# First four tiles of a hybrid decoder layer projected weight block by weight block, on eight Trainium2 cores

## Chip, cores and metric

The kernel runs on all 8 cores of one Trainium2 chip. Every core does the same program on its own part of the batch, and the cores exchange nothing. The metric is the device time in microseconds of the slowest core. Two runs of the kernel before gave a median of 718.2 us (717.8 and 718.59).

## What is computed

One inference step of a hybrid layer, cut to what matters:

```python
cond = silu(c) @ w_ada + b_ada;  shift, scale, gate = split(cond, 3)
h = x * (1 + scale) + shift
z = h @ w_in            # q_a 512, k_a 128, v_a 128, g_a 512, q_r, k_r, v_r, g_r 512 each
o_a = window_attention(q_a, k_a, v_a, sinks)           # 8 q heads, 2 kv heads, window 128
o_r, S = retention(rotary(q_r), rotary(k_r) * rs, v_r) # 4 heads of 128, state S from chunk to chunk
y = concat(o_a * silu(g_a), groupnorm(o_r) * gn_w * silu(g_r)) @ w_out
x = LayerNorm(alpha * x + gate * y)
```

A core has two sequences of 2048 rows (x_prompt) and 16 short ones of 8 rows with caches and states (x_sample). Outputs are the new x and the new windows and states.

## The kernel before

The work is cut into 33 units `u` of 128 rows: 16 tiles of the first sequence, the sample unit `SM` (u = 16), 16 tiles of the second. Four tiles form a group of 512 rows whose x, transposed, is loaded into `xT`, modulated by ScalarE (`modulate`, one call for half or all of a group) into `hT`, and used twice: `project_T` makes q and k of the attention for the whole group (five chunks, spread over slots by the table `TSLOT`), and `project` makes, tile by tile, the blocks `qr`, `kr`, `vr`, `ga`, `gr` of 512 columns (8 matmuls of 128x512 each) and `va` of 128 columns.

Each engine's program is written out by hand, in order, and the engines meet by semaphores: `t_` is counted up by TensorE, `a_` by ScalarE, `v_` by VectorE, `p_` by GpSimd, `d_` by DMAs. TensorE's slot u does the score matrix of tile u (L375), its state product (L469), its attention scores, and, between those, the six projections of tile u + 1, then the output projection of tile u - 1 (L359) and the attention sum of tile u. VectorE's slot u begins with `retention_weights` (L909) and holds `silu_gates` of tile u, the window limit, the state update, the group statistics, `rotate_cos` and `rotate_sin` of tile u + 1 (L800 to L808), then `gate_out`, `attention_finish` (from L883), `residual` and `row_stats` (to L874).

PSUM has 8 banks: 0 and 1 for qr and kr, 2 and 3 for ga and gr and later for the output projection, 4 and 5 for scores, 6 for retention, 7 for vr and the state.

Ahead of slot 0 there is a prologue. GpSimd issues in one queue four blocks of w_ada (for shift and scale), the eight blocks of w_in in the order `q ka qr kr vr ga gr va`, half of w_out, and then, into the buffers `sld` and `cch`, the two blocks of w_ada that make the gate (L1092). SyncE issues in its own queue cT, biases, x of group 0, some small constants (`smalls`, `identb`, `lims`, `esink`, `maskR`), the rotation tables of tiles 0 and 1 (128 rows of 1 KB each), and, once `gr` is in, the table of tile 2, the other half of w_out and `gbc` (the gate's bias). In the prologue TensorE makes shift and scale (L432), the five chunks of group 0, and all projections of tile 0. The gate columns are computed in slot 1 (`gate_columns`, L410), VectorE adds the bias to them (L992 to L994), and the first output projection waits for that. The transposes of the gated result (`turn_mixed`, L1179, mixT<-mixed) and the load of x of the second group (`load_xT(1)`) are on SyncE's queue.

```python
                if u == 1:                        # TensorE, slot 1
                    e.wait_ge(v_sg, at(u))
                    gate_columns()
...
        e.wait_ge(t_cond, 4)                      # GpSimd, prologue
        for g in range(4, 6):
            e.dma_start(out=stage[g - 2], in_=wada[g]).then_inc(d_wa[g], 16)
```

## Time and profile before

| what | value |
|---|---|
| median of the runs | 718.2 us |
| the profiled execution, its time | 720.56 us |
| its slowest core, first to last instruction | 719.0 us (core 2) |
| the other cores | 712.1 to 717.9 us |
| TensorE busy | 610.3 us, 85% |
| VectorE busy | 521.8 us, 73% |
| ScalarE, GpSimd busy | 346.0 us, 335.9 us |

All times below are of core 2, in us from the span's start. The profiled execution took 1.6 us more than its slowest core's span, and 2.4 us more than the median of the runs. In the first 110 us the core's DMA engines are busy almost without a break and TensorE only in part; from slot 3 on TensorE is busy for about nine tenths of the time.

### The profile page before, as it was taken

The page shows a single profiled execution, that of the slowest core. Times are in us where ns is not written, and L with a number is a line of the kernel's source. Part 1 is how long each engine was busy: PE and PEld are TensorE (multiplying, and loading weights), DVE is VectorE, ACT ScalarE, POOL GpSimd, SP SyncE. Part 2 cuts the span into 40 slices and gives each one's busy share as a digit, 9 for nine tenths or more (in the row PEclk, how much of TensorE's full clock was granted, in tenths as well). Part 3 has the DMA queues.
Part 4 walks back from the last instruction along what each step waited for, and adds up shares of the span by engine and source line. Part 5 has one row for each costly group of instructions (what it writes and reads, how often), then busy time and mean ns, then how long its engine had stood idle before and what let it go on. Part 6 is the DMA issues. An engine that isn't in the chain of part 4 may idle for free.

```text
span 719.0 us, 13960 instructions; the slowest of 8 cores (712.1 to 719.0 us)
## 1 busy us (share of the span) xinstructions
PE 610.3 (85%) x4109; PEld 307.5 (43%) x4180; DVE 521.8 (73%) x1409; ACT 346.0 (48%) x561; POOL 335.9 (47%) x220
## 2 busy tenths in 40 slices
PE   0145686899999999998998799899999999999963
PEld 0122243444545554454454444454544554454431
DVE  1001166966987998889995559876988998899986
ACT  0031143746654664544556454645744665455441
POOL 4001022553644665455666016544555564556654
PEclk9999898999999999999999979999999999999996
DMA  8999997694565244436727857653273223223222
GB/s 156 193 179 171 174 220 180 175 237 90 147 147 95 82 125 81 95 86 164 203 86 189 247 165 211 162 155 81 64 229 96 82 82 82 81 82 83 75 81 103
DMA packets 67562, 97.68 MB, mean 136 GB/s; under 512 B 44032, under 2 KB 49408, under 8 KB 64928
## 3 DMA queue, kind: packets, MB, share of 16 engines
q1 hardware_dynamic: 60688, 81.58, 41.5%
q0 software_dynamic: 6800, 15.21, 13.9%
q8 instruction: 35, 0.57, 0.4%
q14 instruction: 39, 0.32, 0.2%
HBM read 79.99 MB, written 24.38 MB: 145 GB/s over the span
## 4 chain that ended last, share of the span: by engine, by line
PE 58%; DVE 11%; another core or an unknown queue 10%; issue 7%; DMA 5%; ACT 4%; POOL 2%; SPq 1%; DVEq 1%; POOLq 0%; ACTq 0%
PE ps L312 29%; PE ps L359 11%; PE ps L329 7%; DMA xt<-wout 4%; PE ps L385 2%; PE ps L347 2%; ACT hT L619 1%; DMA xT_s<-srT 1%; PE ps L469 1%; ACT qaT L634 1%; POOL ot L1044 1%; DVE mixed L890 1%; DVE rA L800 1%; PE ps L420 1%
## 5 line engine op out<-in xcount | busy, mean ns | idle before, releaser
L359 PE MATMUL ps<-wog,mixT 128*128 128x512 bf16 x525 | 123.6, 389 | 7.7 <-DVE gS L994 5.5
L1044 POOL TENSOR_TENSOR ot<-ot,lnw_bc 128x1024 f32<-128x1024 f32 x32 | 75.1, 2347 | 117.4 <-ACT ot L680 112.1
L1065 POOL TENSOR_TENSOR qkr<-rA,rB 128x1024 bf16<-128x1024 f32 x33 | 83.2, 2521 | 33.8 <-DVE rB L808 29.2
L359 PEld LDWEIGHTS ps<-wog,mixT 128*128 128x128 bf16 x528 | 52.4, 100 | 72.7 <-issue 14.1
L1052 POOL TENSOR_TENSOR scr<-scr,smalls_s 128x1 f32<-128x1 f32 x33 | 20.4, 618 | 127.4 <-DVE scr L871 127.4
L1046 POOL TENSOR_TENSOR ot<-ot,lnb_bc 128x1024 f32<-128x1024 f32 x32 | 75.7, 2365 | 5.2 <-DVE scr L830 0.4
L909 DVE TENSOR_TENSOR Pr<-ps,maskR_s 128x512 bf16<-128x512 f32 x33 | 22.8, 692 | 71.2 <-PE ps L375 71.2
L672 ACT ACTIVATE mixed<-rc,scr 128x128 bf16<-128x128 f32 x132 | 42.2, 390 | 64.4 <-POOL scr L1058 64.4
L312 PE MATMUL ps<-wsb_vr,hT 128*128 128x512 bf16 x261 | 65.4, 394 | 5.0 <-DMA wsb_vr<-w_vr 4.7
L312 PE MATMUL ps<-wsb_gr,hT 128*128 128x512 bf16 x261 | 64.5, 391 | 3.6 <-DMA wsb_gr<-w_gr 3.2
L312 PE MATMUL ps<-wsb_ga,hT 128*128 128x512 bf16 x250 | 60.9, 386 | 4.7 <-DMA wsb_ga<-w_ga 3.2
L619 ACT ACTIVATE hT<-xT_s,condT 128x512 bf16<-128x512 f32 x64 | 46.3, 799 | 36.2 <-DVE condT L950 36.2
L312 PE MATMUL ps<-wsb_kr,hT 128*128 128x512 bf16 x251 | 59.9, 379 | 2.9 <-DMA wsb_kr<-w_kr 2.2
L312 PE MATMUL ps<-wsb_qr,hT 128*128 128x512 bf16 x248 | 59.8, 383 | 2.5 <-DVE Pr L909 1.7
L664 ACT ACTIVATE tg<-ps 128x1024 f32<-128x1024 f32 x33 | 33.7, 1022 | 58.5 <-PE ps L312 58.5
L329 PE MATMUL ps<-hT,wsb_q 128*128 128x512 bf16 x212 | 52.4, 393 | 9.9 <-ACT hT L619 9.3
L1058 POOL TENSOR_TENSOR scr<-scr,smalls_s 128x4 f32<-128x4 f32 x33 | 33.6, 1019 | 55.4 <-DVE scr L830 55.4
L890 DVE SCALAR_TENSOR_TENSOR mixed<-ps,scr,sg 128x64 bf16<-128x64 f32 x264 | 53.7, 276 | 6.5 <-DVE scr L885 6.4
L800 DVE TENSOR_TENSOR rA<-ps,tabt 128x1024 f32<-128x1024 f32 x33 | 39.9, 1210 | 24.4 <-PE ps L312 24.4
L720 ACT ACTIVATE Eb<-ps 128x1024 bf16<-128x1024 f32 x30 | 30.7, 1023 | 48.9 <-PE ps L385 48.9
L658 ACT COPY qkrT<-ps 128x1024 bf16<-128x1024 bf16 x33 | 33.3, 1009 | 32.2 <-PE ps L347 32.2
L895 DVE TENSOR_TENSOR Eb<-Eb,lims_s 128x1024 bf16<-128x1024 bf16 x64 | 45.8, 715 | 3.7 <-ACT Eb L713 2.2
(153 smaller groups left out, 1116.2 us busy)
## 6 DMA issues: line engine op xcount, KB each, us to landing
xT_s<-xT SPq DMA_DIRECT2D x8, 2048.0 KB, 11.5
xt<-xp SPq DMA_DIRECT2D x32, 512.0 KB, 5.0
yp<-ot SPq DMA_DIRECT2D x31, 512.0 KB, 2.6
tabt<-tabs SPq DMA_DIRECT2D x33, 128.0 KB, 4.7
wog<-wada POOLq DMA_DIRECT2D x2, 1024.0 KB, 16.8
sld<-wada POOLq DMA_DIRECT2D x2, 1024.0 KB, 43.2
cch<-wada POOLq DMA_DIRECT2D x2, 1024.0 KB, 50.9
sld<-srT SPq DMA_DIRECT2D x8, 256.0 KB, 5.7
```

The source lines that it names most:

```text
L312: ins = e.matmul(bank(bk, 0, w), h_src(u, kc), wsb[key][:, kc, :], start=kc == 0, stop=kc == 7)
L329: ins = e.matmul(bank(bk), wt, hTg[g % 2][:, kc, :], start=kc == 0, stop=kc == 7)
L359: ins = e.matmul(bank(2 + nh), mixT[:, kc, :], wog[:, kc, nh * 512:(nh + 1) * 512], start=kc == 0, stop=kc == 7)
L619: ins = e.activation(out=hTg[g % 2][:, kc, :], in_=xTg[:, kc, :], func=AF.Identity, bias=condT[:, kc, b:b + 1], scale=condT[:, 8 + kc, b:b ...
L664: e.activation(out=tg[:], in_=banks(2), func=AF.Tanh, scale=0.5).then_inc(a_tg, 1)
L672: ins = e.activation(out=mixed[:, 512 + h * 128:640 + h * 128], in_=rc[:, h, :], func=AF.Copy, scale=rstd[:, h:h + 1])
L800: e.tensor_tensor(rA[:].rearrange("p (h d) -> p h d", h=8), banks(0).rearrange("p (h d) -> p h d", h=8), cc, ALU.mult)
L890: ins = e.scalar_tensor_tensor(mixed[:, hd * 64:hd * 64 + 64], view[:, hd // 4, hd % 4, 0:64], rden[:, hd:hd + 1], sg[:, u % 2, hd * 64:hd ...
L895: e.tensor_tensor(view, view, lim3.broadcast_to(shape), ALU.min).then_inc(done, 1)
L1044: e.tensor_tensor(o, o, lnw_bc[:], ALU.mult).then_inc(p_lnw, 1)
L1046: e.tensor_tensor(o, o, lnb_bc[:], ALU.add).then_inc(p_yout, 1)
L1065: e.tensor_tensor(qkr[:].rearrange("p h d -> p (h d)"), rA[:], rB[:], ALU.add).then_inc(p_qk, 1)
```

## The change

The first four tiles (`E_TILES`) are all projected in the prologue, each weight block for all four tiles before the next block. Each tile has a pair of PSUM banks (`E_PAIR`: 6 and 7, 4 and 5, 2 and 3, 0 and 1). qr and kr go to a pair, vr then to the lower bank once VectorE has rotated (`v_rot`), ga again to the lower bank, gr to the upper. The four rotations alternate between the buffers rA, rB and tg, gS; the tables of tiles 2 and 3 are loaded at the start, into `rc`. tanh and silu of the gates run by halves (`t_zga`, `a_tga`, `v_sga`). Results of tiles 1 to 3 are kept in `sld` and `cch` (the program's names in the rows below), so the two gate blocks of w_ada now go to `xT`, after group 0 was modulated. `va` is loaded ahead of `ga`. The gate columns are computed in slot 0 and their bias added at the end of VectorE's slot 0; the folding of the group weight into w_out moves from ScalarE's slot 1 to its slot 0. Slots 0 to 2 then project nothing; slot 3 projects tile 4 as before. x of the second group is loaded by GpSimd, after the gate columns, at the end of its slot 0. The cache loads move from GpSimd's slot 2 to slot 4. `gbc` is loaded ahead of the half of w_out.

```diff
+    E_TILES = 4
+    E_PAIR = [6, 4, 2, 0]
...
         e.wait_ge(d_wi["qr"], 16)
-        project(0, 0, "qr", None)
+        for t in range(E_TILES):
+            project(t, E_PAIR[t], "qr", None)
         e.wait_ge(d_wi["kr"], 16)
-        project(0, 1, "kr", t_zqk)
+        for t in range(E_TILES):
+            e.wait_ge(a_T, 5 if E_PAIR[t] == 0 else 1 + E_PAIR[t] // 2)
+            project(t, E_PAIR[t] + 1, "kr", t_zqk)
         e.wait_ge(d_wi["vr"], 16)
-        e.wait_ge(a_T, 4)
-        project(0, 7, "vr", t_zvr)
+        for t in range(E_TILES):
+            e.wait_ge(v_rot, at(t))
+            project(t, E_PAIR[t], "vr", t_zvr)
...
         e.wait_ge(d_wi["ga"], 16)
-        project(0, 2, "ga", None)
+        for t in range(E_TILES):
+            e.wait_ge(a_vr, at(t))
+            project(t, E_PAIR[t], "ga", t_zga)
...
-                if u == 1:
-                    e.wait_ge(v_sg, at(u))
+                if u == 0:
+                    e.wait_ge(v_sg, 3)
                     gate_columns()
...
-                if u == 1:
-                    fold_group_weight()
...
                     evacuate_qkrT(u + 1)
-                    tanh_gates(u + 1)
+                    if u == 0:
+                        fold_group_weight()
+                    if E_TILES <= u + 1:
+                        tanh_gates(u + 1)
...
+        for t in range(E_TILES):
+            rotate_cos(t, E_PAIR[t])
+            rotate_sin(t, E_PAIR[t])
...
-        e.wait_ge(t_cond, 4)
+        e.wait_ge(a_hT, 1)
         for g in range(4, 6):
-            e.dma_start(out=stage[g - 2], in_=wada[g]).then_inc(d_wa[g], 16)
+            e.dma_start(out=stage[g], in_=wada[g]).then_inc(d_wa[g], 16)
...
-            if u == 2:
+            if u == 0:
                 e.wait_ge(t_gate, 1)
+                e.dma_start(out=xT[:], in_=d_xT[1]).then_inc(d_xl1, 16)
+            if u == 4:
...
-        load_tab(0)
-        load_tab(1)
+        for t in range(E_TILES):
+            load_tab(t)
         e.wait_ge(d_wi["gr"], 16)
-        load_tab(2)
+        e.dma_start(out=gbc[:], in_=d_bgate.partition_broadcast(128)).then_inc(d_c2, 16)
```

TensorE's prologue and slot 0, up to the gate columns (L329 and L360 are `project_T`, L312 and L343 `project`, L490 the va blocks, L347 and L378 the transposes of the rotated q and k, L410 and L441 the gate columns). Before, from the prologue's first chunk into slot 0:

```order
L329 MATMUL ps<-hT,wsb_q 128x512 x32
L329 MATMUL ps<-hT,wsb_ka 128x512 x8
L312 MATMUL ps<-wsb_qr,hT 128x512 x8
L312 MATMUL ps<-wsb_kr,hT 128x512 x8
L312 MATMUL ps<-wsb_vr,hT 128x512 x8
L312 MATMUL ps<-wsb_ga,hT 128x512 x8
L312 MATMUL ps<-wsb_gr,hT 128x512 x8
L347 MATMUL ps<-identb_s,qkr 128x128 x8
L312 MATMUL ps<-wsb_va,hT 128x128 x8
L375 MATMUL ps<-qkrT 128x128 x4
```

And in the changed kernel:

```order
L360 MATMUL ps<-hT,wsb_q 128x512 x32
L360 MATMUL ps<-hT,wsb_ka 128x512 x8
L343 MATMUL ps<-wsb_qr,hT 128x512 x32
L343 MATMUL ps<-wsb_kr,hT 128x512 x32
L343 MATMUL ps<-wsb_vr,hT 128x512 x32
L378 MATMUL ps<-identb_s,qkr 128x128 x8
L490 MATMUL ps<-wsb_va,hT 128x128 x32
L343 MATMUL ps<-wsb_ga,hT 128x512 x32
L343 MATMUL ps<-wsb_gr,hT 128x512 x32
L406 MATMUL ps<-qkrT 128x128 x4
L517 MATMUL ps<-vr_b,ks_b 128x128 x4
L416 MATMUL ps<-qaT,kaT 128x512 x2
```

Each block now has four times the matmuls, and the projections of tiles 1 to 3 have left slots 0 to 2.

TensorE around the gate columns. Before, they stand in slot 1, between projections of tile 2 and ahead of the first output projection:

```order
L312 MATMUL ps<-wsb_kr,hT 128x512 x8
L385 MATMUL ps<-qaT,kaT 128x512 x2
L410 MATMUL ps<-sld,maskR_s 128x512 x8
L410 MATMUL ps<-cch,maskR_s 128x512 x8
L312 MATMUL ps<-wsb_vr,hT 128x512 x8
L359 MATMUL ps<-wog,mixT 128x512 x16
```

In the changed kernel they stand in slot 0, right behind tile 0's retention product, and ahead of the attention sum of tile 0 (L451) and of all of slot 1:

```order
L532 MATMUL ps<-vr_b,Pr 128x128 x4
L441 MATMUL ps<-xT_s,maskR_s 128x512 x16
L451 MATMUL ps<-va,Eb 128x65 x8
L378 MATMUL ps<-identb_s,sld 128x128 x8
L406 MATMUL ps<-qkrT 128x128 x4
```

All other work of slot 0 behind them, and slot 1, now waits in TensorE's queue for the last block of w_ada.

VectorE at the end of slot 0 and the start of slot 1 in the changed kernel (L956 to L963 are `attention_finish`, L1084 to L1086 the gate's bias, L982 `retention_weights`, L968 the window limit):

```order
L956 TENSOR_TENSOR scr<-ps,esink 128x8
L958 RECIPROCAL scr<-scr 128x8
L963 SCALAR_TENSOR_TENSOR mixed<-ps,scr,sg 128x64 x8
L1084 TENSOR_TENSOR gbc<-ps,gbc 64x1024
L1085 TENSOR_TENSOR gbc<-ps,gbc 32x1024
L1086 TENSOR_TENSOR gS<-ps,gbc 32x1024
L982 TENSOR_TENSOR Pr<-ps,maskR_s 128x512
L968 TENSOR_TENSOR Eb<-Eb,lims_s 128x1024
```

Before, the same three additions stood late in slot 1, behind the retention weights, the limits and the statistics of tile 1:

```order
L895 TENSOR_TENSOR Eb<-Eb,lims_s 128x1024
L992 TENSOR_TENSOR gbc<-ps,gbc 64x1024
L993 TENSOR_TENSOR gbc<-ps,gbc 32x1024
L994 TENSOR_TENSOR gS<-ps,gbc 32x1024
L850 TENSOR_TENSOR ot<-ps,gbc 128x512
```

So the additions have moved ahead of all of tile 1's work on VectorE.

## Rows read from the trace of the kernel before

**Rows 1.** Waits of TensorE in the first 150 us: total, times, longest; the gate columns' wait.

```profile
PE ps L410 <- DMA cch<-wada: 0.2, 1, 0.2
```

**Rows 2.** Timeline: start, duration, engine, line: issues of four DMAs.

```profile
6.95 1.31 SPq L1149 DMA_DIRECT2D tabt<-tabs  x2
...
41.50 0.54 POOL L1092 DMA_DIRECT2D cch<-wada  x1
...
120.06 0.38 SPq L1138 DMA_DIRECT2D xT_s<-xT  x1
...
126.62 1.33 SPq L1179 DMA_TRANSPOSE mixT<-mixed  x1
```

**Rows 3.** DMA issues of SyncE from 6.9 to 7.4: count, KB, us to landing.

```profile
tabt<-tabs SPq DMA_DIRECT2D x1, 128.0 KB, 54.3
```

**Rows 4.** The same, 7.4 to 8.2, median of the first two tables.

```profile
tabt<-tabs SPq DMA_DIRECT2D x2, 128.0 KB, 57.2
```

**Rows 5.** The same, 80 to 85: the third table.

```profile
tabt<-tabs SPq DMA_DIRECT2D x1, 128.0 KB, 11.1
```

**Rows 6.** The same, 115 to 125: x of the second group.

```profile
xT_s<-xT SPq DMA_DIRECT2D x1, 2048.0 KB, 13.0
```

**Rows 7.** Tile wada: landing of its six blocks, of which cch's second is the longest.

```profile
DMA to landing us min/median/max: 11.0/32.4/65.9
```

**Rows 8.** Line L1179, issue at 126.6, then issue at 142.8: us to landing.

```profile
DMA to landing us min/median/max: 7.5/7.5/7.5
...
DMA to landing us min/median/max: 3.1/3.1/3.1
```

**Rows 9.** Timeline of the prologue, with the idle time before in brackets.

```profile
57.09 1.89 PE L312 MATMUL ps<-wsb_qr,hT 128*128 128x512 bf16 x8
...
63.23 1.22 DVE L800 TENSOR_TENSOR rA<-ps,tabt 128x1024 f32<-128x1024 f32 x1 [22.46 <-PE ps L312]
...
67.75 3.20 PE L312 MATMUL ps<-wsb_vr,hT 128*128 128x512 bf16 x8 [4.69 <-DMA wsb_vr<-w_vr]
```

**Rows 10.** Timeline of slot 3: two blocks back to back.

```profile
164.51 1.89 PE L312 MATMUL ps<-wsb_ga,hT 128*128 128x512 bf16 x8
...
166.24 1.89 PE L312 MATMUL ps<-wsb_gr,hT 128*128 128x512 bf16 x8
```

**Rows 11.** Timeline of slot 1.

```profile
104.02 2.18 ACT L687 ACTIVATE wog<-ot,gnwf 128x1024 bf16<-128x1024 f32 x2
...
108.99 1.89 PE L410 MATMUL ps<-cch,maskR_s 128*128 128x512 bf16 x8
...
116.45 1.22 DVE L994 TENSOR_TENSOR gS<-ps,gbc 32x1024 f32<-32x1024 f32 x1
...
118.14 5.32 PE L359 MATMUL ps<-wog,mixT 128*128 128x512 bf16 x16 [5.53 <-DVE gS L994]
```

**Rows 12.** Timeline of slot 2, to the start of slot 3.

```profile
129.52 0.69 DVE L909 TENSOR_TENSOR Pr<-ps,maskR_s 128x512 bf16<-128x512 f32 x1
...
131.85 0.88 DVE L978 SCALAR_TENSOR_TENSOR Sst<-Sst,ps 128x128 f32<-128x128 f32 x4
...
133.49 1.02 ACT L720 ACTIVATE Eb<-ps 128x1024 bf16<-128x1024 f32 x1 [1.54 <-PE ps L385]
...
135.32 0.58 ACT L644 CAST vr_b<-ps 128x512 bf16<-128x512 f32 x1 [0.29 <-PE ps L312]
135.80 5.75 ACT L619 ACTIVATE hT<-xT_s,condT 128x512 bf16<-128x512 f32 x8
...
139.89 0.16 DVE L883 TENSOR_TENSOR scr<-ps,esink 128x8 f32<-128x8 f32 x1
...
142.07 1.25 DVE L859 SCALAR_TENSOR_TENSOR ot<-xt,ot 128x1024 f32<-128x1024 f32 x1
...
145.30 0.15 DVE L874 TENSOR_SCALAR scr<-scr 128x1 f32<-128x1 f32 x1
...
151.65 0.69 DVE L909 TENSOR_TENSOR Pr<-ps,maskR_s 128x512 bf16<-128x512 f32 x1 [6.19 <-PE ps L375]
```

More of the change, by code:

```diff
@@ L198, in build_program @@
     hTg = [hT[:, k, :].rearrange("p (c t) -> p c t", c=8) for k in range(2)]
+    early = [sld[:].rearrange("p a b -> p (a b)").bitcast(BF16), cch[:]]
+    early_qkr = [early[0][:, k * 1024:(k + 1) * 1024].rearrange("p (h d) -> p h d", h=8) for k in range(3)]
+    early_vr = [early[0][:, 3072:3584], early[0][:, 3584:4096], early[1][:, 0:512]]
+    early_vr = [v.rearrange("p (h d) -> p h d", h=4) for v in early_vr]
+    early_sg = [early[1][:, 512 + k * 1024:1536 + k * 1024] for k in range(2)]
     hTs = hT[:, 0, 0:1024].rearrange("p (c t) -> p c t", c=8)
@@ L260, in last_tile, with tab_of, rot_of, qkr_of @@
         return UNITS[u] is not None and UNITS[u][1] == NT - 1
+    E_TILES = 4
+    E_PAIR = [6, 4, 2, 0]
+    def tab_of(u):
+        return rc[:].rearrange("p h d -> p (h d)")[:, (u - 2) * 256:(u - 1) * 256] if 2 <= u < E_TILES else tabt[:, u % 2, :]
+    def rot_of(u):
+        return (tg[:], gS[:]) if u in (1, 3) else (rA[:], rB[:])
+    def qkr_of(u):
+        return early_qkr[u - 1] if 0 < u < E_TILES else qkr[:]
+    def vr_of(u):
+        return early_vr[u - 1] if 0 < u < E_TILES else vr_b[:]
+    def sg_of(u):
+        return early_sg[u - 2] if 2 <= u < E_TILES else sg[:, u % 2, :]
     def h_src(u, kc):
@@ L281, in build_program @@
     d_tab = [sem("d_tab%d" % k) for k in range(2)]
+    d_tab23 = [sem("d_tab23_%d" % k) for k in range(2)]
     d_y = [sem("d_y%d" % k) for k in range(2)]
@@ L346, in qk_transposes @@
             for h in range(8):
-                ins = e.transpose(bankb(0)[:, h * 128:(h + 1) * 128], qkr[:, h, :], identb[:])
+                ins = e.transpose(bankb(bk)[:, h * 128:(h + 1) * 128], qkr_of(u)[:, h, :], identb[:])
             ins.then_inc(t_qkr, 1)
@@ L663, in tanh_gates @@
                 e.wait_ge(v_sg, u)
-            e.activation(out=tg[:], in_=banks(2), func=AF.Tanh, scale=0.5).then_inc(a_tg, 1)
+            e.activation(out=tg[:], in_=banks(bk), func=AF.Tanh, scale=0.5).then_inc(a_tg, 1)
         def scale_groups(u):
@@ L698, in act_program @@
         for c in range(5):
-            evacuate_T(0, c, 4 + c % 4)
-        evacuate_vr(0)
-        tanh_gates(0)
-        evacuate_qkrT(0)
-        evacuate_va(0)
+            evacuate_T(0, c, 1 + 2 * (c % 4))
+        for t in range(E_TILES):
+            evacuate_vr(t, E_PAIR[t])
+        evacuate_qkrT(0, E_PAIR[0] + 1)
+        e.wait_ge(t_zva, E_TILES)
+        for t in range(E_TILES):
+            evacuate_va(t, t * 128)
+        for t in range(E_TILES):
+            e.wait_ge(t_zga, at(t))
+            if t == 0:
+                e.wait_ge(p_qk, E_TILES)
+            else:
+                e.wait_ge(v_sga, t)
+            e.activation(out=tg[:, 0:512], in_=bank(E_PAIR[t]), func=AF.Tanh, scale=0.5).then_inc(a_tga, 1)
+        for t in range(E_TILES):
+            e.wait_ge(t_zg, at(t))
+            if t > 0:
+                e.wait_ge(v_sg, t)
+            e.activation(out=tg[:, 512:1024], in_=bank(E_PAIR[t] + 1), func=AF.Tanh, scale=0.5).then_inc(a_tg, 1)
         e.wait_ge(d_c1, 80)
@@ L951, in dve_program @@
                             bcol[:, 4 * g:4 * g + 4].unsqueeze(2).broadcast_to([P, 4, 18]), ALU.add).then_inc(v_cond, 1)
-        rotate_cos(0)
-        rotate_sin(0)
+        for t in range(E_TILES):
+            rotate_cos(t, E_PAIR[t])
+            rotate_sin(t, E_PAIR[t])
+        for t in range(E_TILES):
+            e.wait_ge(a_tga, at(t))
+            e.scalar_tensor_tensor(sg_of(t)[:, 0:512], tg[:, 0:512], 1.0, bank(E_PAIR[t]), ALU.add, ALU.mult).then_inc(v_sga, 1)
+        for t in range(E_TILES):
+            e.wait_ge(a_tg, at(t))
+            e.scalar_tensor_tensor(sg_of(t)[:, 512:1024], tg[:, 512:1024], 1.0, bank(E_PAIR[t] + 1), ALU.add,
+                                   ALU.mult).then_inc(v_sg, 1)
         for u in range(U + 2):
@@ L1085, in pool_program @@
         e.memset(va1[:, :, :, 64:65], 2.0).then_inc(p_ones, 1)
-        for k in ("q", "ka", "qr", "kr", "vr", "ga", "gr", "va"):
+        for k in ("q", "ka", "qr", "kr", "vr", "va", "ga", "gr"):
             e.dma_start(out=wsb[k][:], in_=d_w[k]).then_inc(d_wi[k], 16)
@@ L1089, in pool_program @@
         e.dma_start(out=wog[:, 0:4, :], in_=wout[0:512].rearrange("(c p) n -> p c n", p=128)).then_inc(d_wo[4], 16)
-        e.wait_ge(t_cond, 4)
+        e.wait_ge(a_hT, 1)
         for g in range(4, 6):
-            e.dma_start(out=stage[g - 2], in_=wada[g]).then_inc(d_wa[g], 16)
+            e.dma_start(out=stage[g], in_=wada[g]).then_inc(d_wa[g], 16)
         e.wait_ge(d_c1, 80)
+        e.wait_ge(t_cond, 3)
         rotate_add(0)
         decay_keys(0)
+        for t in range(1, E_TILES):
+            rotate_add(t)
         for u in range(U + 2):
@@ L1203, in sp_program @@
         e.dma_start(out=maskR[:, 0, :], in_=d_maskR[0]).then_inc(d_c1, 16)
-        load_tab(0)
-        load_tab(1)
+        for t in range(E_TILES):
+            load_tab(t)
         e.wait_ge(d_wi["gr"], 16)
-        load_tab(2)
+        e.dma_start(out=gbc[:], in_=d_bgate.partition_broadcast(128)).then_inc(d_c2, 16)
         for k in range(4):
@@ L1210, in sp_program @@
             e.dma_start(out=dst, in_=wout[512 + k * 128:640 + k * 128, :]).then_inc(d_wo[k], 16)
-        e.dma_start(out=gbc[:], in_=d_bgate.partition_broadcast(128)).then_inc(d_c2, 16)
         for u in range(U + 2):
             live = u < U
-            if u + 2 < U and live and u > 0:
+            if E_TILES <= u + 2 < U:
                 load_tab(u + 2)
```

181 lines of the change are left out of this document (105 added, 76 removed).

## Prediction

> **What bounds the kernel now.** I read the waits of TensorE first, for the start of the kernel, then the landing times of the DMAs there, then the timeline of slots 0 to 3. The reader is to see three things. First, from slot 3 on nothing changes, and TensorE is close to full there: two blocks of 8 matmuls start 1.73 us apart [rows 10], so what the change is worth is how much earlier slot 3 starts. I measure that by VectorE's first instruction of a slot, L909, and call it r(u). Before, r(2) = 129.5 and r(3) = 151.65 [rows 12]. Second, the last block of w_ada lands at 41.5 + 65.9 = 107.4 us [rows 2, 7], and the gate columns stood only 0.2 us for their data [rows 1]: TensorE had other work up to then, and its second half of them ran from 108.99 to some 110.8 [rows 11]. Third, between that and slot 3 the chain is not TensorE's: the bias is added until 117.7, the output projection of tile 0 starts at 118.14, after 5.53 us idle, and takes 5.32 us, at half clock in its first part [rows 11]; in slot 2 the modulation on ScalarE and the chunk behind it are waited for, and VectorE stands 6.19 us ahead of r(3) [rows 12].
>
> So the change brings forward TensorE work of 3 tiles, but the point where the chain goes on, the end of the gate columns (I call it G), hangs on a DMA. G was 110.8.
>
> **The prologue with four tiles.** qr starts at 57.1 [rows 9] and lasts 4 x 1.73 = 6.9 us, to 64.0; kr, whose weights are in before that, to 70.9. Then vr of a tile waits for its rotation. A rotation is a pass of 1.22 us [rows 9] and two half passes, 2.4 us in all: tile 0 is done at 68.2, tile 1 at 70.6. Tiles 2 and 3 need tables that stand last in SyncE's queue. Table 0 landed at 6.95 + 54.3 = 61.3 [rows 2, 3]; the median of both is 57.2 [rows 4], so table 1 took 60.1 from 7.5 and landed at 67.6, 6.3 us later, while GpSimd's queue was full. Two more of the same size give 73.9 and 80.2. Rotation 3 then ends at 82.6, and vr of tile 3 runs from 82.7, not from 76. TensorE has been idle for 4.6 us before it; after 4.69 us of idleness a block took 3.20 us in place of 1.73 [rows 9], so 86.0. The transposes of tile 0 and the four va blocks are together 40 matmuls of 128 columns, a quarter of a 512-column one each: 5 x 0.43 = 2.2, 88.2. ga and gr, whose weights are long in: 8 x 1.73 = 13.8, 102.0. The half gates have no row of their own; a half tanh and a half silu cost at least nothing beyond the last block and at most two full passes, 2.2 us; I take 1.3, as half of that with the hand-overs: 103.3. L909 0.7 and the retention product 0.4: TensorE comes to the gate columns at 104.4 and has done their first half at 106.1.
>
> **G.** There the last block of w_ada is waited for. Its queue position is the same; SyncE's queue holds one table more ahead of it. A table costs it nothing at least, and at most the share of a load alone in its queue, 128 of 2048 KB in 13.0 us [rows 6], 0.8 us. I take 0.8: 108.2. The wait is 2.1 us, too short to lose the clock if the 4.69 us row is the measure, so the second half takes 1.75: G = 110.0, or 111.5 at half clock. G moves by 0.8 us only, though TensorE has all projections of four tiles behind it. They are out of slots 1 and 2, and that is where the gain must come from.
>
> **From G to r(1).** Attention sum of tile 0 0.5, `attention_finish` 142.07 - 139.89 = 2.2 [rows 12], three additions of 1.24 us, 3.7 [rows 11]: r(1) = G + 6.5. Before they came at the end of slot 1; now tile 1's work is queued behind them.
>
> **Slot 1.** ScalarE's folding of w_out (4 x 1.09 [rows 11]) is now behind the copy of the transposes, from G + 2.2 to G + 6.6; the exponentials of tile 1, 1.0 us [rows 12], are queued behind it, so the window limit starts at G + 8.0 and not at G + 7.2: 0.8 us lost. L909 to the end of the state update was 129.52 to 132.73 with a silu of 1.1 us within [rows 12], so 2.1 + 0.8: G + 9.4. The output projection of tile 0 waits for it. It also needs the transposes of tile 0, issued at G + 2.8. A transpose with little about it lands after 3.1 us; the one at 126.62 took 7.5 [rows 8] and landed at 134.1, just behind the x load of the second group, issued ahead of it in the same queue, 120.06 + 13.0 = 133.1 [rows 2, 6]. Bounds are G + 5.9 and G + 10.3. I take the short one, as the x load is now in the other queue: G + 9.4 holds.
>
> The Trainium skill, page DMA: Bandwidth & Descriptors, section SWDGE vs HWDGE vs iDMA, says that descriptors of GpSimd's queue and those of the hardware queue go to different queues in a DMA engine, which serves them in turn. By that rule the x load is not ahead of the transposes and the sum is as I have it; by the row of 7.5 us alone the gain would be 0.9 us smaller.
>
> TensorE has done little since G, so I give the output projection its 5.32 us: G + 14.8. At full clock it would be 3.6. The second half of `gate_out` 0.8, and from L883 to the end of L874 145.45 - 139.89 = 5.6 [rows 12]: r(2) = G + 21.2 = 131.2. That is 1.7 us later than before: up to here the change loses.
>
> **Slot 2.** It was 151.65 - 129.52 = 22.1 us long. ScalarE's second exponentials waited 1.54 us for scores behind the kr block, now gone; the copy of vr, 0.58 and 0.29 idle before it, is gone [rows 12], so the modulation starts 2.4 us earlier. Behind the modulation TensorE has the chunk, the transposes and a second chunk as before, without ga, gr and va: 2 x 1.73 + 0.43 = 3.9. Together 6.3: slot 2 takes 15.8 us. VectorE needs 145.45 - 129.52 = 15.9 less the silu and the rotation, 3.6: 12.3, so it is hidden. x of the second group is loaded by GpSimd from G on; it is wanted by ScalarE at r(2) + 3.9 = G + 25 and took 13.0 [rows 6], so it costs nothing. r(3) = 147.0.
>
> **The sum.** -0.8 (G) + 2.5 (G to r(2), 21.2 in place of 18.7) - 6.3 (slot 2) = -4.6 us. Slot 3 projects tile 4 as before and is TensorE's, as is the rest; the cache loads move from slot 2 to slot 4 and are wanted only at the sample unit, cost nothing. The profiled execution of 720.56 us would be 716.0, its span 714.4; the runs' median is 2.4 us under that execution, so I predict 713.6.
>
> **Rivals.**
> 1. *Faster, the tables are in time or the last block lands early.* If the tables do not follow each other at 6.3 us, TensorE is at the gate columns some 8 us sooner and G is whatever the DMA gives. For it: less is queued in SyncE's queue once the constants are in. Against it: 6.3 us between two tables. With the block 2 us earlier and the output projection at full clock (1.7), the gain is 8.3, or 710; I allow 4 more for slot 1. 709, down to 706.
> 2. *Slower, the tables are late.* The third table, loaded alone at 80.75, took 11.1 us [rows 5], while GpSimd's queue was full. At 11.1 each, tables 2 and 3 land at 78.7 and 89.8, 9.6 us after my time. The slack of 2.1 us goes, G moves by 7.5, and the kernel takes 721. It turns slower than before when table 3 lands after 80.2 + 2.1 + 4.6 = 86.9. For it: that row. Against it: the pair before it, loaded in the very stretch at issue.
> 3. *The time is the same, slots 1 and 2 give nothing.* Gate columns at half clock (+1.5), the transposes at 7.5 us (+0.9), ScalarE or the x load late in slot 2 (+1 to 2): 717.5. For it: GpSimd's issue after G leaves its load nothing in hand if it takes more than 25 us. Against: 13.0.
> 4. *A large gain, over 2%.* It would need most of the 27 us of projections removed from slots 0 to 2 to come off the end; that G is tied to 107.4 us speaks against it.
>
> **Chances.** Forecast (711.5 to 716.5) 0.55; rival 1 0.16; rival 2 0.12; rival 3 0.12; rival 4 0.05. The range from 707 to 720 leaves out most of rival 4 and half of rival 2, and a little of the rest. A measurement of this kernel tells 2% from no change, 14.4 us; faster by more is rival 4 and a sliver of 1, slower by more would need rival 2 twice over. 0.06, 0.91, 0.03.
>
> **What would show it.** Tables 2 and 3 landing near 74 and 80; a gap of some 4.6 us in TensorE ahead of vr of tile 3; TensorE at the gate columns at 104 and waiting for DMA some 2 us; G at 110; slot 1 starting at 116.5 on VectorE, slot 2 at 131, slot 3 at 147; from there no difference. The prediction is wrong if the last block lands away from 108, or if slot 3 does not keep its length.

## Result, and the profile after

The changed kernel took 719.94 us, median of 43 runs, beside 719.0 us of the kernel before, median of 42 runs on the same chips. The ratio is 1.0017, with a 95% interval from 1.001 to 1.0025: 1.2 us slower, where I had forecast 4.6 us faster. A second run of the same kernel gave 1.0017 again. All projections of tiles 1 to 3 left the slots, as intended, and no time came of it.

The profiled execution of the changed kernel took 724.24 us. Its slowest core is core 1; the other cores took 710.7 to 717.9 us. The mean span of the eight cores is 715.6 us, and 715.5 before, so one core's span is no measure of a difference this small. I therefore read single waits on core 1, and sizes as means over the eight cores. The head of the page, with busy time, share and instructions:

```profile
span 722.7 us, 14054 instructions; the slowest of 8 cores (710.7 to 722.7 us)
...
PE 614.6 (85%) x4180; PEld 307.4 (43%) x4180; DVE 526.2 (73%) x1413; ACT 347.9 (48%) x565; POOL 336.9 (47%) x221
```

TensorE is busy for 85% of the span, as before (614.6 us beside 610.3), so it is mainly the place of its work that differs. Where it went shows in a table by stage. Columns: window, its length, then busy time and instructions of PE, PEld, DVE, ACT and POOL, the granted clock of TensorE, the DMA share and GB/s. The kernel before, core 2:

```profile
60.00:110.00 50.00, 33.02 (x171) 15.10 (x176) 19.24 (x55) 13.43 (x20) 8.81 (x6) 0.86 1.03 189
110.00:180.00 70.00, 60.29 (x371) 29.62 (x375) 49.58 (x128) 36.87 (x59) 29.16 (x20) 0.93 0.73 171
```

The changed kernel, core 1:

```profile
60.00:110.00 50.00, 40.38 (x216) 19.04 (x214) 19.31 (x36) 11.95 (x24) 12.46 (x7) 0.96 1.01 185
110.00:180.00 70.00, 48.06 (x308) 23.52 (x309) 46.76 (x132) 36.45 (x55) 21.15 (x15) 0.81 0.54 162
```

TensorE did 7.4 us more in the first window and 12.2 us less in the second, at a lower granted clock. The second window did not get shorter: it got emptier. What made it empty is in TensorE's waits of the first 150 us (in total, times, longest):

```profile
PE ps L441 <- DMA xT_s<-wada: 6.3, 1, 6.3
PE ps L390 <- DMA mixT<-mixed: 5.8, 1, 5.8
...
PE ps L343 <- DVE gS L881: 3.8, 1, 3.8
```

The first answers to the 0.2 us of [rows 1]: the gate columns, which used to come when their data was there, now wait 6.3 us. The second is the first output projection, which waits 5.8 us for its transposes. The third is the gap ahead of vr of tile 3, as forecast. The landings behind them, from DMA issues and from the tile wada, answer to [rows 4, 6, 7, 8]:

```profile
tabt<-tabs SPq DMA_DIRECT2D x2, 128.0 KB, 59.6
rc<-tabs SPq DMA_DIRECT2D x2, 128.0 KB, 62.5
...
DMA to landing us min/median/max: 12.8/33.7/63.7
...
xT_s<-xT POOLq DMA_DIRECT2D x1, 2048.0 KB, 12.7
...
mixT<-mixed SPq DMA_TRANSPOSE x1, 11.5
```

The last wada block, issued at 48.6, lands at 112.3. The x load, issued at 116.53, lands at 129.2; the transpose, issued at 118.83 in the other queue, at 130.3. On the timeline of core 1 (start, duration, engine, line, then the idle time before in brackets) the prologue and slot 0 answer to [rows 9, 11]:

```profile
76.14 1.89 PE L343 MATMUL ps<-wsb_vr,hT 128*128 128x512 bf16 x8 [0.29 <-DVE rB L881]
79.28 1.22 DVE L873 TENSOR_TENSOR tg<-ps,rc 128x1024 f32<-128x1024 f32 x1 [3.29 <-DMA rc<-tabs]
81.85 3.37 PE L343 MATMUL ps<-wsb_vr,hT 128*128 128x512 bf16 x8 [3.83 <-DVE gS L881]
...
94.39 7.07 PE L343 MATMUL ps<-wsb_gr,hT 128*128 128x512 bf16 x32
101.30 0.39 PE L406 MATMUL ps<-qkrT 128*128 128x128 bf16 x4
...
104.19 1.89 PE L441 MATMUL ps<-xT_s,maskR_s 128*128 128x512 bf16 x8
112.39 3.57 PE L441 MATMUL ps<-xT_s,maskR_s 128*128 128x512 bf16 x8 [6.31 <-DMA xT_s<-wada]
...
122.36 0.69 DVE L982 TENSOR_TENSOR Pr<-ps,maskR_s 128x512 bf16<-128x512 f32 x1
...
130.67 4.89 PE L390 MATMUL ps<-wog,mixT 128*128 128x512 bf16 x16 [5.81 <-DMA mixT<-mixed]
...
141.61 0.69 DVE L982 TENSOR_TENSOR Pr<-ps,maskR_s 128x512 bf16<-128x512 f32 x1
...
156.24 0.69 DVE L982 TENSOR_TENSOR Pr<-ps,maskR_s 128x512 bf16<-128x512 f32 x1
```

TensorE is at the gate columns at 104.19, within 0.3 us of the forecast. Their first half takes 1.89 us; the second, behind 6.31 us of idleness, is the same eight matmuls and takes 3.57. What the clock did, in PE's windows of core 1 (busy time and instructions, granted clock, DMA share, GB/s):

```profile
104.00:106.00 2.00, 1.94 (x11) 1.00 0.95 240
106.00:112.00 6.00, 0.08 (x1) 0.78 0.77 244
112.30:116.00 3.70, 3.61 (x13) 0.50 0.05 19
```

The granted clock is 1.00 (2.4 GHz) in the first half and 0.50 (1.2 GHz) in the second. On core 7 a much shorter wait, ahead of the first half, had the same effect. TensorE had done only short products between waits there since its last long block ended at 99.68, and the granted clock was 1.00 up to 103.4 and 0.58 behind it:

```profile
103.49 3.13 PE L441 MATMUL ps<-xT_s,maskR_s 128*128 128x512 bf16 x8 [1.14 <-DMA xT_s<-wada]
```

The stages, as means over eight cores of one profile each. G is the end of the gate columns, r(u) the start of VectorE's slot u, "block" the landing of the last wada block, "block - vr" that landing less the landing of w_vr, which takes out how fast a chip's DMA happened to be (w_vr landed from 67.7 to 69.4, and at 70.2 in one run).

| kernel | block | block - vr | G | r(1) | r(2) | r(3) | r(4) |
|---|---|---|---|---|---|---|---|
| before | 108.2 | 38.9 | 111.1 | 102.4 | 129.4 | 150.8 | 172.5 |
| changed | 110.6 | 41.2 | 114.2 | 120.5 | 137.8 | 152.4 | 174.3 |

Before, G stands inside slot 1; in the changed kernel it stands ahead of it. In slot 3 the two run alike, 21.7 and 21.9 us. The changed kernel is 1.6 us behind at r(3), 2.7 us behind from r(9) to r(12), 1.8 us behind at r(16), and level at r(17), behind the sample unit, which took 41.3 us in this profile of the kernel before and 38.3 to 40.3 us in all the others, also in the kernel before with two tables more (39.9). So the start loses some 1.6 us, which is close to the 1.2 us of the medians; the two profiles alone, level at the end, would not have shown a loss.

### The profile page after: what moved, and what is told of

Read it like the earlier page. It is cut to its first block, busy times and chain, and to the rows that moved or that the text cites. A ratio compares the mean times of both kernels' runs of the same rounds, so it can differ in the third digit from the quotient of the medians.

```text
span 722.7 us, 14054 instructions; the slowest of 8 cores (710.7 to 722.7 us)
## 1 busy us (share of the span) xinstructions
PE 614.6 (85%) x4180; PEld 307.4 (43%) x4180; DVE 526.2 (73%) x1413; ACT 347.9 (48%) x565; POOL 336.9 (47%) x221
## 4 chain that ended last, share of the span: by engine, by line
PE 63%; DVE 13%; DMA 9%; issue 5%; ACT 4%; POOL 2%; another core or an unknown queue 1%; DVEq 1%; POOLq 0%; SPq 0%; ACTq 0%
PE ps L343 33%; PE ps L390 10%; PE ps L360 9%; DMA wsb_q<-w_q 6%; PE ps L416 2%; PE ps L378 2%; DMA mixT<-mixed 2%; ACT hT L676 1%; DVE rA L873 1%; DVE rc L910 1%; DVE mixed L963 1%; DVE scr L893 1%; PE ps L451 1%; PE ps L517 1%
## 5 line engine op out<-in xcount | busy, mean ns | idle before, releaser
L1148 POOL TENSOR_TENSOR qkr<-rA,rB 128x1024 bf16<-128x1024 f32 x30 | 75.9, 2530 | 28.1 <-DVE rB L881 23.3
L343 PE MATMUL ps<-wsb_vr,hT 128*128 128x512 bf16 x264 | 64.7, 390 | 4.1 <-DVE gS L881 3.8
L343 PE MATMUL ps<-wsb_qr,hT 128*128 128x512 bf16 x264 | 63.2, 385 | 0.0
L343 PE MATMUL ps<-wsb_kr,hT 128*128 128x512 bf16 x264 | 62.1, 380 | 0.0
L343 PE MATMUL ps<-wsb_ga,hT 128*128 128x512 bf16 x264 | 61.8, 379 | 0.3 <-DVE ot L923 0.3
L343 PE MATMUL ps<-wsb_gr,hT 128*128 128x512 bf16 x264 | 61.9, 379 | 0.0
L360 PE MATMUL ps<-hT,wsb_q 128*128 128x512 bf16 x224 | 53.9, 387 | 8.1 <-DMA wsb_q<-w_q 7.0
L873 DVE TENSOR_TENSOR rA<-ps,tabt 128x1024 f32<-128x1024 f32 x30 | 36.3, 1209 | 27.7 <-PE ps L343 27.7
L789 ACT ACTIVATE Eb<-ps 128x1024 bf16<-128x1024 f32 x30 | 30.8, 1025 | 51.1 <-PE ps L416 51.1
L963 DVE SCALAR_TENSOR_TENSOR mixed<-ps,scr,sg 128x64 bf16<-128x64 f32 x248 | 50.4, 276 | 5.3 <-DVE scr L958 5.2
L982 DVE TENSOR_TENSOR Pr<-ps,maskR_s 128x512 bf16<-128x512 f32 x33 | 22.8, 691 | 38.6 <-PE ps L406 38.6
L721 ACT ACTIVATE tg<-ps 128x1024 f32<-128x1024 f32 x29 | 29.7, 1024 | 40.3 <-PE ps L343 40.3
L968 DVE TENSOR_TENSOR Eb<-Eb,lims_s 128x1024 bf16<-128x1024 bf16 x64 | 45.1, 705 | 4.4 <-ACT Eb L784 3.2
```

The costliest lines, as they stand in the source:

```text
L343: ins = e.matmul(bank(bk, 0, w), h_src(u, kc), wsb[key][:, kc, :], start=kc == 0, stop=kc == 7)
L360: ins = e.matmul(bank(bk), wt, hTg[g % 2][:, kc, :], start=kc == 0, stop=kc == 7)
L873: e.tensor_tensor(rot_of(u)[0].rearrange("p (h d) -> p h d", h=8), banks(bk).rearrange("p (h d) -> p h d", h=8), cc, ALU.mult)
L963: ins = e.scalar_tensor_tensor(mixed[:, hd * 64:hd * 64 + 64], view[:, hd // 4, hd % 4, 0:64], rden[:, hd:hd + 1], sg_of(u)[:, hd * 64:hd ...
L968: e.tensor_tensor(view, view, lim3.broadcast_to(shape), ALU.min).then_inc(done, 1)
L1148: e.tensor_tensor(qkr_of(u).rearrange("p h d -> p (h d)"), rot_of(u)[0], rot_of(u)[1], ALU.add).then_inc(p_qk, 1)
```

## Experiments

Every kernel was timed against the kernel before on its own chip. A ratio below 1 is faster than the kernel before.

### x of the second group on SyncE's queue again

In the changed kernel, the x load is issued by SyncE in its slot 1, behind tile 0's transposes and `load_x(1)`, and not by GpSimd:

```diff
             if u == 0:
-                e.wait_ge(t_gate, 1)
-                e.dma_start(out=xT[:], in_=d_xT[1]).then_inc(d_xl1, 16)      # GpSimd
...
                 load_x(1)
+                e.wait_ge(t_gate, 1)
+                e.dma_start(out=xT[:], in_=d_xT[1]).then_inc(d_xl1, 16)      # SyncE
```

> The changed kernel, but x of group 2 is loaded by SyncE in slot 1, behind x of tile 1, as in the kernel before. Theory A (a transpose does not land while a large load is in flight, whichever queue the load stands in: in the changed kernel it landed 1.1 us behind the x load on the cores looked at, 6.9 to 11.5 us after issue): with the load issued later the first transpose lands within 3 to 4 us, TensorE no longer waits for it (5.8 us before L390 on core 1), and slot 2 starts 21 us after the gate columns' end instead of 22 to 25.7; slot 3 starts about 2.5 us earlier on the mean of the cores, time near 717.5. Rival B (the transpose is slow there for its own reasons, the bias and x loads or the cold start): it still takes 7 us or more and the time stays at 720. Risk for both: x of group 2 lands too late for the modulation in slot 2, which would show as a wait of L676 and make it slower than 720.

Measured: 715.02 us beside 716.07, ratio 0.9996 (0.9984 to 1.0007): the loss is gone, no gain comes. The first transpose lands after 3.2 us on all eight cores. Timeline of core 1:

```profile
107.64 3.57 PE L441 MATMUL ps<-xT_s,maskR_s 128*128 128x512 bf16 x8 [6.06 <-DMA xT_s<-wada]
...
117.63 0.69 DVE L982 TENSOR_TENSOR Pr<-ps,maskR_s 128x512 bf16<-128x512 f32 x1
...
120.99 5.92 PE L390 MATMUL ps<-wog,mixT 128*128 128x512 bf16 x16 [0.87 <-DVE Sst L1060]
```

The output projection starts 3.4 us behind r(1) here, and 8.3 us behind it in the changed kernel. (In the mean of the cores it is 3.5 us here and 5.8 us there: core 1 is the extreme.) From r(1) to r(2) it is 15.4 us in the mean, not 17.3. So a transpose that is in SyncE's queue does suffer from a load in GpSimd's.

Part of the wait has only moved. The second transposes, of tile 1, now stand behind the x load in SyncE's own queue; they land about 1 us behind it on every core, 5.2 to 7.4 us after their issue, and the second output projection waits for them on seven cores. On core 1:

```profile
137.14 6.37 PE L390 MATMUL ps<-wog,mixT 128*128 128x512 bf16 x16 [1.67 <-DMA mixT<-mixed]
```

With that, r(2) to r(3) takes 15.5 us in the mean, not 14.6: 16.7 to 16.9 us on cores 0 to 2, where this wait is longest (1.7 to 2.5 us). ScalarE waits for the x load on no core. The landings (issue + time to landing) of three of the profiles:

| kernel | x load lands, cores 0 to 7 | transpose lands behind it by |
|---|---|---|
| changed | 121.7, 129.2, 126.6, 121.8, 125.0, 127.0, 121.9, 125.4 | 1.0 to 1.1 us |
| bias last (below) | 121.6, 115.2, 118.7, 121.6, 121.6, 118.6, 123.3, 118.5 | 1.0 to 1.1 us |
| x by SyncE | 133.1 to 137.9, issued 6.1 to 6.6 us after the transpose | (the transpose lands 16 to 19 us ahead of it) |

The Trainium skill, page DMA: Bandwidth & Descriptors, section SWDGE vs HWDGE vs iDMA, says that a DMA engine takes from the two kinds of queue in turn. Taken alone, that would let a small transpose through ahead of the end of the load. Its landing, which is what the trace gives, came behind the load's on 16 of 16 cores, so for the landing the measurement decides. Whether the bytes were written sooner no run here shows. The wait for the last block stays at 2.9 to 6.2 us, and that is the larger loss.

### Gate columns in slot 1

The changed kernel with the gate columns, the bias and GpSimd's x load in slot 1, so that slot 0 and the start of slot 1 do not wait for the block:

```diff
-                if u == 0:
+                if u == 1:
                     e.wait_ge(v_sg, 3)
                     gate_columns()
```

> The changed kernel, but the gate columns, their bias and the x load that waits for them are back in slot 1 (the columns behind the second scores, as before). Theory C (the loss sits in what is queued behind the wait for the last block of w_ada, which lands at about 110.6 now): the attention of tile 0, the folding and slot 1 up to the limits run during the wait, slot 2 starts about 19 us after the gate columns' end as in the kernel before, not 22 to 25, and slot 3 starts 3 us or more earlier than in the changed kernel: 716 to 717. Rival D (the transposes set it, so the placement is no matter): within 1 us of 720; the first transpose is issued about 10 us earlier here and no longer meets the x load, so if D holds through the load only, the second transpose shows the wait instead.

Measured: 727.18 us, ratio 1.0153 (1.013 to 1.0176), slower. The waits of TensorE and ScalarE from 100 to 150 us, core 5:

```profile
ACT hT L676 <- DMA xT_s<-xT: 8.6, 1, 8.6
...
PE ps L390 <- DVE gS L1077: 4.4, 1, 4.4
```

No engine waits for the block now: the gate columns start at 113.49, when it has been there for 6 us. But everything that hangs on them comes later, the bias and the output projection behind it (4.4 us), and above all the x load, which goes into the same buffer as the blocks: GpSimd issues it at 134.8 on this core, and it lands at 146.8. r(2) to r(3) takes 24.1 us in the mean.

### Both edits

The same, with the x load issued by SyncE.

> Both edits: gate columns in slot 1 and x of group 2 by SyncE. Theory A and C together: not more than the better of the two alone by 1 us, as the first transpose is already clear of the load with the gate columns in slot 1; 715.5 to 717. If the x load now lands too late (issued some 3 us after the gate columns' end, wanted 17 us later), the modulation waits and it is worse than with the gate columns alone moved.

Measured: 719.09 us, ratio 1.0054 (1.003 to 1.0077). r(2) to r(3) is 17.0 us, so most of the loss of the kernel above was the x load. It is still slower than the changed kernel. The gate columns in slot 1 are no cure: r(1) is at 106.8, 11 us sooner, and r(2) is not sooner at all (134.9, beside 133.3 with them in slot 0).

### The kernel before with two tables more

The kernel before, with two more table loads of 128 KB behind the first two in SyncE's queue, into `rc`, which nobody reads:

```diff
         load_tab(0)
         load_tab(1)
+        for k in range(2):
+            e.dma_start(out=..., in_=d_tabs[2 + k]).then_inc(d_xt, 16)
```

> The kernel before, with two more table loads (tiles 2 and 3, into rc, where nothing reads them) behind the two first ones in SyncE's queue; the load of tile 2's table further on stays. Theory E (the tables take the later landing of the last block: 108.2 to 110.6 us on the mean of the cores): the last block lands at 109.5 to 110.5, gr at 83 in place of 81.75. Rival F (the bias row ahead of w_out, or xT as the target, or four tiles of matmuls): the last block lands within 0.5 us of 108.2. Time as before within 1.5 us either way.

Measured: 716.45 us in one run, beside 716.07 for the kernel before. The block lands 39.0 us behind w_vr, and 38.9 in the kernel before, where the three kernels timed on the same chip as this one and with the bias ahead of w_out have 40.1 to 40.5. No cost of the tables shows; they are not where the 2.4 us of the block come from.

### The gate's bias behind w_out

The changed kernel, with the load of `gbc` behind the four loads of w_out in SyncE's queue, where it stood before:

```diff
-        e.dma_start(out=gbc[:], in_=d_bgate.partition_broadcast(128)).then_inc(d_c2, 16)
         for k, dst in ...:
             e.dma_start(out=dst, in_=wout[512 + k * 128:640 + k * 128, :]).then_inc(d_wo[k], 16)
+        e.dma_start(out=gbc[:], in_=d_bgate.partition_broadcast(128)).then_inc(d_c2, 16)
```

> The changed kernel with the gate's bias loaded behind the half of w_out, as before the change. Asked: where the later landing of the last block comes from; measured from the landing of vr (mean of the cores) it was 38.9 us before, 41.2 in the changed kernel, 40.1 to 40.5 in its variants, 39.0 with two more tables in the kernel before. If the order of bias and w_out is the cause, 39.0 to 39.5; if it is not, 40 to 41. Time as the changed kernel within 1 us either way, since the exact 0.5 to 1 us lies within what single runs differ by.

Measured: 716.19 us in one run, beside 716.16 for the kernel before. The block lands 38.7 us behind w_vr, not 41.2 (41.4 in the repeat, 40.2, 40.5 and 40.1 in the three other kernels with the bias first). So the place of one load of 512 KB, spread to 128 partitions, costs the other queue's last block 1.4 to 2.7 us. The size is no better known than that, as the kernels with the bias first differ among themselves by 1.3 us from chip to chip. The same edit in another kernel below, where the two blocks stand further ahead in the queue, goes the same way and is smaller (30.3 us behind w_vr, beside 30.8 to 31.3 in four profiles with the bias first). r(3) is at 147.7, where the changed kernel has 152.4; 1.4 us of that is this chip's earlier w_vr. One run says only that the changed kernel's loss is not seen here. This profile also holds three waits of different length ahead of the same eight matmuls. Timelines of cores 1, 5 and 6, in this order:

```profile
104.32 1.89 PE L441 MATMUL ps<-xT_s,maskR_s 128*128 128x512 bf16 x8 [1.70 <-DMA xT_s<-wada]
...
106.47 2.92 PE L441 MATMUL ps<-xT_s,maskR_s 128*128 128x512 bf16 x8 [2.19 <-DMA xT_s<-wada]
...
108.34 3.49 PE L441 MATMUL ps<-xT_s,maskR_s 128*128 128x512 bf16 x8 [3.36 <-DMA xT_s<-wada]
```

Behind 1.70 us the block is at full rate, behind 2.19 it loses 1.0 us of its own, behind 3.36 it loses 1.6. The last wait alone does not set the loss, though: the same eight matmuls took 3.13 us behind 1.14 on core 7 of the changed kernel, 3.57 behind 1.54 on core 6 of its repeat, and only 2.39 behind 2.88 on core 4 of the kernel with x by SyncE. The wait of 2.1 us that I had forecast was no safe one.

### Gate blocks ahead of w_out in GpSimd's queue

The x load by SyncE as in the first experiment, and the half of w_out (`wog`) behind the two wada blocks in GpSimd's queue, not ahead of them:

```diff
-        e.wait_ge(t_cond, 1)
-        e.dma_start(out=wog[:, 0:4, :], in_=wout[0:512]...).then_inc(d_wo[4], 16)
         e.wait_ge(a_hT, 1)
         for g in range(4, 6):
             e.dma_start(out=stage[g], in_=wada[g]).then_inc(d_wa[g], 16)
+        e.wait_ge(t_cond, 1)
+        e.dma_start(out=wog[:, 0:4, :], in_=wout[0:512]...).then_inc(d_wo[4], 16)
```

> As the run with x of group 2 by SyncE, and the two gate blocks of w_ada are issued ahead of the first half of w_out in GpSimd's queue (the half of w_out is wanted only by the first output projection). Theory G (the gain of the four-tile prologue is lost because the gate columns wait for the queue's last block): the last block of w_ada lands some 8 us earlier, near 100, TensorE comes to the gate columns at 100 to 103 and no longer waits, keeps its clock, and the gate columns end at 103.5 to 106 in place of 111.5. All later starts move with it, slot 3 to 142 or 143 from 148.8: some 6 us faster than that run, ratio to the kernel before 0.989 to 0.992. Rival H (something behind the gate columns holds, the second halves of w_out landing at 110): the output projection of tile 0 starts no earlier than 118 and the gain is 2 us or less.

Measured: 711.01 us beside 716.16, ratio 0.9921 (0.9902 to 0.9941), faster. Timeline of core 1:

```profile
102.97 3.61 PE L441 MATMUL ps<-xT_s,maskR_s 128*128 128x512 bf16 x16
...
116.23 5.10 PE L390 MATMUL ps<-wog,mixT 128*128 128x512 bf16 x16 [0.93 <-DVE Sst L1060]
```

The last block lands at 99.6, 8.4 us sooner than with the x edit alone, and is in before TensorE comes for it. All 16 matmuls run in 3.61 us, at full clock. G is 105.9 in the mean, where it was 111.6 with the x edit alone; r(1) is 5.7 us sooner, r(4) 5.0 us. This one edit of order turns no gain into 0.8%, so the wait for the last block is what held the change down. The order was not tried in the kernel before, nor without the x edit.

### The tables ahead of the constants, too

As above, and the four rotation tables ahead of `maskR`, `lims` and `esink` in SyncE's queue (the three constants get a semaphore of their own, `d_cm`):

```diff
+        for t in range(E_TILES):
+            load_tab(t)
         e.dma_start(out=maskR[:, 0, :], in_=d_maskR[0]).then_inc(d_cm, 16)
         e.dma_start(out=lims[:], in_=d_lims).then_inc(d_cm, 16)
         e.dma_start(out=esink[:], in_=sinks.partition_broadcast(128)).then_inc(d_cm, 16)
-        for t in range(E_TILES):
-            load_tab(t)
```

> As the run before it, and the four rotation tables stand ahead of lims, esink and maskR in SyncE's queue (on a semaphore of their own). The wait for the fourth table and the cold block behind it (3.8 us idle and 1.6 us more on core 1 of the changed kernel) go; TensorE's prologue ends 4 to 6 us earlier. Theory G': now TensorE's prologue sets the end of the gate columns, so they end 2 to 5 us earlier again (until the last block of w_ada at about 100 stops it), slot 3 at 139 to 141: ratio 0.984 to 0.989. Rival H as before: w_out lands at 110 and holds the first output projection, no more than 1 us is won.

Measured: 710.57 us, ratio 0.9922 (0.99 to 0.9944), the same as without it. r(1) comes 3.8 us sooner (108.4), and r(1) to r(2) takes 19.5 us, not 15.9: what is won ahead of slot 1 is waited for inside it. The next kernel shows for what.

### x of the second group first in SyncE's slot 1

As above, with the x load right behind the first of SyncE's loads in slot 1 (`load_gate(0)`), ahead of the LayerNorm weights and of x of tile 1 (`load_x(1)`):

```diff
                 load_gate(0)
+                e.wait_ge(t_gate, 1)
+                e.dma_start(out=xT[:], in_=d_xT[1]).then_inc(d_xl1, 16)
...
                 load_x(1)
-                e.wait_ge(t_gate, 1)
-                e.dma_start(out=xT[:], in_=d_xT[1]).then_inc(d_xl1, 16)
```

> As the run before it, with x of group 2 loaded by SyncE ahead of the layer-norm weights and x of tile 1. In three cores of the run with x by SyncE alone slot 2 took 16.7 us and not 14.6, as the modulation waited for x. Expected: slot 2 takes 14.6 us on all cores, 0.5 to 2 us faster than the run before it. Rival: x of tile 1 or the second transpose now stand behind 2 MB and are late, 0 to 3 us slower.

Measured: 709.3 us, ratio 0.9897 (0.9876 to 0.9918), the lowest time of all. Slot 2 takes 14.8 us in the mean, and 14.9 in the kernel above, so the wait for which the load was moved was mostly gone before; it had been one for the transposes, as said above, and not ScalarE's for x. Timeline of core 0, ScalarE's folding of w_out and what follows it:

```profile
109.53 1.15 ACT L744 ACTIVATE wog<-xt,gnwf 128x1024 bf16<-128x1024 f32 x1 [1.56 <-DMA xt<-wout]
...
109.73 0.69 DVE L983 TENSOR_TENSOR Pr<-ps,maskR_s 128x512 bf16<-128x512 f32 x1
...
112.31 1.15 ACT L744 ACTIVATE wog<-xt,gnwf 128x1024 bf16<-128x1024 f32 x1 [1.64 <-DMA xt<-wout]
113.36 1.00 ACT L784 ACTIVATE Eb<-ps 128x1024 bf16<-128x1024 f32 x1
...
116.88 5.72 PE L390 MATMUL ps<-wog,mixT 128*128 128x512 bf16 x16 [1.76 <-DVE Sst L1061]
```

The folding waits for w_out block by block, and the exponentials of tile 1 stand behind it on ScalarE, then VectorE's state update, then the output projection. This is the term of 0.8 us in my sum (the folding ahead of the exponentials), which grows once G no longer hides it. Repeated on another chip it gave 709.75 us, ratio 0.9917 (0.9898 to 0.9935):

> The run with x ahead of the layer-norm weights once more, for the next one to be compared with on the same chip: ratio to the kernel before 0.9885 to 0.991.

The two intervals overlap each other and those of the two kernels above, so between the three orders nothing is shown; that they are 0.8 to 1.0% faster than the kernel before is.

### The changed kernel again, and the folding in slot 1

> The changed kernel itself, unaltered, on the chip of the run after it, so that both are set against the same runs of the kernel before. It measured 1.0017 (1.001 to 1.0025) elsewhere: 0.999 to 1.005 expected here, with the last block of w_ada 40 us or more behind vr, and the first transpose landing 1 us behind the x load on every core.

Measured: 720.03 us beside 718.52, ratio 1.0017 (1.0005 to 1.003). Block - vr is 41.4, G 114.1, r(3) 152.2: from G on the stages repeat within 0.3 us. The first transpose again lands about 1 us behind the x load on all eight cores.

The kernel with x first, with the bias behind w_out and the folding behind tile 1's first exponentials in slot 1:

```diff
                     evacuate_qkrT(u + 1)
-                    if u == 0:
-                        fold_group_weight()
...
+                if u == 1:
+                    fold_group_weight()
```

> As the run with x ahead of the layer-norm weights, and two more: the bias is loaded behind the half of w_out, and ScalarE folds the group weight into w_out in its slot 1 behind the first exponentials, as in the kernel before, not in slot 0 ahead of them. In that run the exponentials of tile 1 stood behind the folding, which waited for w_out (VectorE 4.05 us ahead of the window limit on core 0), and the first output projection began at 116.9. Theory I (w_out's landing at 110 to 112 is the next limit, and the exponentials only stand behind it by their place): the limit no longer waits, the output projection begins at 113 to 114.5, right behind the last folding, slot 3 at 139 to 140: ratio 0.985 to 0.988. Rival: the second exponentials, now behind the folding, hold the attention sum of tile 1, and nothing is won: 0.989 to 0.991.

Measured: 714.26 us, ratio 0.9936 (0.992 to 0.9952), no better than without these edits; r(1) to r(4) are all later (116.9 and 168.9 at the ends, beside 108.7 and 164.0; 2 us of that is this chip's later w_vr). Timeline of core 0:

```profile
112.04 1.22 DVE L1085 TENSOR_TENSOR gbc<-ps,gbc 64x1024 f32<-64x1024 f32 x1 [7.05 <-DMA gbc<-bgate]
```

The bias itself is now what comes last, and VectorE stands 7.05 us for it at the end of slot 0. With G at 102 to 105 the bias may not be last in the queue; with G at 110, where the bias alone was moved, VectorE did not wait for it. The folding was then tried without the move of the bias:

> As that run, with only the folding moved to ScalarE's slot 1 and the bias again ahead of w_out. With the bias behind w_out VectorE's additions waited for it (slot 1 at 116.9 in place of 108.7), which gave back more than the folding won. Theory I (w_out's landing is the next limit, the exponentials need not stand behind it): slot 1 at 108.7, the first output projection at 113 to 114.5 against 115.6 on the mean, slot 3 some 1.5 us earlier: ratio 0.986 to 0.989. Rival (the transposes, which land behind the first half of w_out near 111.5, or the slow first output projection set it): within 0.5 us of the run beside it.

Measured: 711.44 us, ratio 0.9938 (0.9914 to 0.9962), beside 0.9917 for the kernel without the edit on the same chip. Timeline of core 5:

```profile
112.55 6.08 PE L390 MATMUL ps<-wog,mixT 128*128 128x512 bf16 x16 [0.85 <-ACT wog L744]
...
132.45 6.36 PE L390 MATMUL ps<-wog,mixT 128*128 128x512 bf16 x16 [5.06 <-DMA mixT<-mixed]
```

The first output projection starts some 3 us sooner in the mean and r(2) comes 2.3 us sooner, at 125.4. But the second output projection then waits 5.06 us on this core for its transposes, issued at 122.0, which land after 10.3 us. Ahead of them in the same queue stand the x load, issued at 113.7 and landed at 126.5, and three more loads. So the time came back as a wait for transposes again, the kind of wait that the first experiment had shown. Which of those loads held them was not tried.

## Why the prediction was wrong

**The failed step is G.** I wrote 110.0, 0.8 us sooner than before; the eight cores have 114.2 in the mean, 3.1 us later than before. Two terms of it were mis-sized.
- *The landing of the last block.* I took +0.8 us, for the tables. It is +2.4 (108.2 to 110.6). No cost of the tables showed (39.0 beside 38.9 us). The bias, which the change puts ahead of w_out, costs 1.4 to 2.7: I had this line of the diff and gave it no cost, although it is in the queue next to the one on which the whole gain hung.
- *The clock.* The wait came to 4.0 to 6.3 us on the eight cores, not 2.1, and the second half ran 3.2 to 3.6 us, not 1.75. (On two cores the first half ran cold as well, 2.63 and 3.13 us.) I had the row that says so, 3.20 us behind 4.69 [rows 9], and put the price in the range (111.5) since I took the wait to be short. The clock's price hung on the landing, so the two were one risk and not two.

**The transposes are the second miss.** I let them land after 3.1 us because the x load is in the other queue; they landed 1.0 to 1.1 us behind that load on every core, 6.9 to 11.5 us after their issue. From G to r(2) I had 21.2 us, the mean is 23.6. I weighed the row of 7.5 us [rows 8] against the rule of the queues, and the row was the one to follow; by it I would have added 0.9 us, and 2.4 were missing.

**What held.** Tables 2 and 3 came late and made a gap of 3.83 us ahead of vr of tile 3 (4.6 forecast), with the block behind it cold, 3.37 us (3.3). TensorE was at the gate columns at 104.19 (104.4). From G to r(1) it was 6.3 us (6.5). Slot 2 shrank to 14.6 us (15.8): the gain for which the change was made is there in full. Slot 3 kept its length (21.9 beside 21.7 us). Behind it I had forecast no difference, and this is open: the mean lag is 1.6 us at r(3), up to 2.7 us in the middle of the first sequence and nothing behind the sample unit.

The sum on means, forecast and measured:

| term | forecast | measured |
|---|---|---|
| G | -0.8 | +3.1 |
| G to r(2) | +2.5 | +5.3 (23.6 in place of 18.3) |
| slot 2 | -6.3 | -6.8 (14.6 in place of 21.4) |
| r(3) | -4.6 | +1.6 |

Rival 3 was nearest. It named both mechanisms, the half clock and the transposes, and gave 717.5; what it lacked is the later block. Rival 2 had the right end and the wrong cause: the tables were late as forecast, and the slack behind them was not used up. The time of 719.94 lies just inside my range, on the side of which I had said 0.12 + 0.12. That it lies inside is owed to the width of the range: the direction was wrong, and one of the two signs that I had named of being wrong came, the block away from 108.

What stays open: why the order of the bias and w_out in SyncE's queue matters to the last block of the other queue, and by what mechanism a transpose waits for a load in the other queue. Both were shown only as times of landing.
